# A two-layer hybrid decoder step: five weight matrices stored tile by tile in HBM

## What was changed

The host stores `w_ada`, `ffn_w_gu`, `ffn_w_down`, `w_in` and `w_out` tile by tile: column tile first, then partition, then the row blocks of that partition. What a partition gets of a tile was eight rows of 128 floats, 512 B each, a matrix row's length apart or more; it is now one stretch of 8 x 128 floats, 4 KB (3 KB for the down tiles of six row blocks). The last 68 columns of `w_in` become an array of their own with tiles of 68 columns. The loads name the same slots in the same order with the same waits, and every other engine's program is unchanged.

```diff
--- before.py
+++ after.py
@@ -472,10 +472,11 @@
             sp.wait_ge(cleared.sem, 1)
             with sp.Fori(0, DEPTH) as l:
 
-                def rows(ap):
-                    return ap.rearrange("a (c p) n -> p (a c) n", p=P)
-
-                ada, w_in, w_out = (layer_of(a[n], l) for n in ("w_ada", "w_in", "w_out"))
+                def tile_of(ap, m, k0=0, k1=DC, cols=P):
+
+                    return ap[:, bass.ds(m, 1), :, k0 * cols:k1 * cols].rearrange("a b p (c n) -> p (a b c) n", n=cols)
+
+                ada, w_in, w_in_last, w_out = (layer_of(a[n], l) for n in ("w_ada", "w_in", "w_in_last", "w_out"))
 
                 def piece(ph, u, n, src):
 
@@ -490,7 +491,7 @@
 
                     with sp.Fori(start, start + (rounds or ph.rounds)) as u:
                         for n in range(RING):
-                            piece(ph, u, n, rows(src[:, :, bass.ds(u * (RING * P) + (first + n) * P, P)]))
+                            piece(ph, u, n, tile_of(src, u * RING + (first + n)))
 
                 def ffn_loads(f, gu_ph, dn_ph, between):
                     gu = layer_of(a["ffn_w_gu"], l)[:, f]
@@ -498,15 +499,13 @@
                     with sp.Fori(0, U_GU) as u:
                         for n in range(RING):
 
-                            piece(gu_ph, u, n,
-                                  rows(gu[:, :, bass.ds(u * (2 * P) + (n // 2) * P + (n % 2) * D_FF, P)]))
+                            piece(gu_ph, u, n, tile_of(gu, u * 2 + (n // 2 + n % 2 * FC)))
                     between()
                     with sp.Fori(0, DC // 2) as u:
                         for n in range(2 * len(DN_K)):
                             m, j = divmod(n, len(DN_K))
-                            k0 = sum(DN_K[:j]) * P
-                            piece(dn_ph, u, n,
-                                  rows(dn[:, k0:k0 + DN_K[j] * P, bass.ds(u * (2 * P) + m * P, P)]))
+                            k0 = sum(DN_K[:j])
+                            piece(dn_ph, u, n, tile_of(dn, u * 2 + m, k0, k0 + DN_K[j]))
 
 
                 sp.wait_ge(vec_free.sem, vec_free.at(l, 0))
@@ -523,7 +522,7 @@
                         sp.dma_start(gates[half:half + HD, g, b // 2, half:half + HD],
                                      layer_of(a[name], l)[:, b].rearrange("a i j -> (a i) j")).then_inc(gate_full.sem, 16)
                 pieces(IN, w_in)
-                piece(IN, PC // RING, 0, rows(w_in[:, :, PC * P:IN_COLS]))
+                piece(IN, PC // RING, 0, tile_of(w_in_last, 0, cols=LAST))
                 key_loads(sp, True, l, 0)
 
                 sp.wait_ge(rope_done.sem, rope_done.at(l, 8))
@@ -1628,6 +1627,14 @@
     return np.ascontiguousarray(np.swapaxes(a, lead, lead + 1))
 
 
+def in_tiles(w, cols=P):
+
+    *lead, k, n = w.shape
+    w = w.reshape(*lead, k // P, P, n // cols, cols)
+    w = np.moveaxis(w, -2, len(lead))
+    return np.ascontiguousarray(np.swapaxes(w, -3, -2)).reshape(*lead, n // cols, P, k // P * cols)
+
+
 OUTS = {"yT": (P, DC, T), "kT": (DEPTH, P, T), "vT": (DEPTH, P, T), "kiT": (DEPTH, HD, T),
         "convT": (DEPTH, P, LC, 3 * NC_), "hT": (DEPTH, P, LC, NC_)}
 
@@ -1656,7 +1663,9 @@
             .reshape(DEPTH, POOL, P, PAGE // 2)], axis=3),
         "v_cache": i["cache_v"].reshape(DEPTH, POOL, PAGE, P),
     }
-    arrays |= {k: i[k] for k in ("w_ada", "ffn_w_gu", "ffn_w_down", "w_in", "w_out", "lru_wa", "lru_wx")}
+    arrays |= {k: in_tiles(i[k]) for k in ("w_ada", "ffn_w_gu", "ffn_w_down", "w_out")}
+    arrays |= {"w_in": in_tiles(i["w_in"][:, :, :PC * P]), "w_in_last": in_tiles(i["w_in"][:, :, PC * P:], LAST)}
+    arrays |= {k: i[k] for k in ("lru_wa", "lru_wx")}
     nc = bacc.Bacc("TRN2", target_bir_lowering=False, num_devices=1)
     arrays = {k: np.ascontiguousarray(v) for k, v in arrays.items()}
     a = {k: nc.dram_tensor(k, v.shape, mybir.dt.from_np(v.dtype), kind="ExternalInput").ap() for k, v in arrays.items()}
```

## What the kernel has to compute

```python
def layer_forward(x, c, ...):
    mod = (c @ w_ada_l + b_ada_l).reshape(c.shape[0], N_MOD, -1)      # w_ada: 1024 x 9216
    sh1, sc1, gt1, sh2, sc2, gt2, sh3, sc3, gt3 = [mod[:, m][:, None, :] for m in range(N_MOD)]
    f = swiglu(rms_norm(x, g[0]) * (1 + sc1) + sh1, w_gu[0], w_dn[0])  # w_gu: 1024 x 5632, w_dn: 2816 x 1024
    x = x + 0.5 * gt1 * rms_norm(f, g[1])
    h = rms_norm(x, g[2]) * (1 + sc2) + sh2
    xl, gl, q, k, v, qi, ki, wi = project(h, w_in_l, pos)              # w_in: 1024 x 2116
    ...                                                                # RG-LRU and sparse paged attention
    y = jnp.concatenate([y_lru, y_att], axis=-1) @ w_o                 # w_out: 1024 x 1024
    x = x + gt2 * rms_norm(y, g[3])
    f = swiglu(rms_norm(x, g[4]) * (1 + sc3) + sh3, w_gu[1], w_dn[1])
    x = x + 0.5 * gt3 * rms_norm(f, g[5])
```

## The kernel as it stood

| | before |
|---|---|
| median of 3 runs | 3134.48 us (3130.05 to 3136.38) |
| span of the profiled execution | 3130.2 us |
| TensorE matmul / weight load busy | 87% / 80% |
| VectorE / ScalarE / GpSimd busy | 46% / 25% / 5% |
| DMA, mean over the span | 291.25 MB, 93 GB/s |

### Its profile

The page is one execution under the profiler, slowest core; times in us unless marked ns, Lnnn a source line. Parts: engine busy times, 40 slices in busy tenths (PEclk is TensorE's granted clock), DMA queues, the critical chain, the costliest instruction groups (busy, mean ns, idle before and its releaser), DMA issues.

```text
span 3130.2 us, 57317 instructions
## 1 busy us (share of the span) xinstructions
PE 2713.2 (87%) x21118; PEld 2508.7 (80%) x21118; DVE 1433.0 (46%) x2006; ACT 777.9 (25%) x1076; POOL 158.9 (5%) x299
## 2 busy tenths in 40 slices
PE   5999897987769579999979998979796796799997
PEld 4999796975546569999969997969674566699997
DVE  3333124365799543332243331244648985533312
ACT  2333023220012233322233320232200122333221
POOL 0000001001330000000000000010113200000000
PEclk9999798975555689999969996989655557899998
DMA  6333623312344112322243326233123531133231
GB/s 201 87 87 87 185 87 88 81 41 61 109 148 120 41 54 87 87 86 74 85 143 88 87 86 190 87 83 79 50 61 114 155 101 44 52 87 87 71 93 66
DMA packets 524669, 291.25 MB, mean 93 GB/s; under 512 B 20545, under 2 KB 518882, under 8 KB 524162
## 3 DMA queue, kind: packets, MB, share of 16 engines
q1 hardware_dynamic: 513154, 266.45, 29.2%
q0 software_dynamic: 11392, 23.23, 2.5%
HBM read 285.85 MB, written 3.77 MB: 93 GB/s over the span
## 4 chain that ended last, share of the span: by engine, by line
PE 77%; issue 9%; DVE 7%; DMA 3%; ACT 2%; SPq 2%; DVEq 0%; POOLq 0%; POOL 0%; ACTq 0%
PE ps L595 61%; PE ps L716 4%; PE ps L714 3%; DMA sb_wslot<-w_ada 2%; PE ps L606 2%; PE ps L615 2%; PE ps L578 1%; DVE sb_x L1172 1%; ACT sb_h L877 1%; PE ps L759 1%; PE ps L736 1%; DVE sb_h L1166 1%; PE ps L780 1%; DVE sb_y L1525 1%; PE ps L769 1%
## 5 line engine op out<-in xcount | busy, mean ns | idle before, releaser
L595 PE MATMUL ps<-sb_h_lo,sb_w_hi 128*128 128x272 f32 x3360 | 696.9, 289 | 0.0
L887 ACT ACTIVATE sb_w_hi<-sb_wslot 128x1024 fp32r<-128x1024 f32 (+2 forms) x322 | 332.9, 1036 | 1443.8 <-PE ps L595 1311.8
L1123 DVE TENSOR_TENSOR sb_w_lo_ffn<-sb_wslot,sb_w_hi 128x1024 fp32r<-128x1024 f32 (+1 forms) x272 | 324.0, 1194 | 777.2 <-ACT sb_w_hi L887 776.7
L595 PE MATMUL ps<-sb_h_hi,sb_w_hi 128*128 128x272 f32 x2816 | 585.7, 289 | 31.2 <-DVE sb_h_lo L1150 31.2
L595 PE MATMUL ps<-sb_h_hi,sb_w_lo_ffn 128*128 128x272 f32 x2816 | 585.1, 289 | 0.0
L595 PEld LDWEIGHTS ps<-sb_h_lo,sb_w_hi 128*128 128x128 f32 x3360 | 531.7, 190 | 0.0
L595 PEld LDWEIGHTS ps<-sb_h_hi,sb_w_hi 128*128 128x128 f32 x2816 | 445.8, 189 | 32.3 <-issue 32.3
L595 PEld LDWEIGHTS ps<-sb_h_hi,sb_w_lo_ffn 128*128 128x128 f32 x2816 | 441.9, 190 | 0.0
L595 PE MATMUL ps<-sb_act_hi,sb_w_hi 128*128 128x272 f32 x1408 | 294.6, 290 | 11.1 <-DVE sb_w_lo_ffn L1123 11.1
L595 PE MATMUL ps<-sb_act_lo,sb_w_hi 128*128 128x272 f32 x1408 | 293.8, 290 | 0.0
L595 PE MATMUL ps<-sb_act_hi,sb_w_lo_ffn 128*128 128x272 f32 x1408 | 293.3, 290 | 0.0
(11 more groups left out here) (220 smaller groups left out, 3141.0 us busy)
## 6 DMA issues: line engine op xcount, KB each, us to landing
sb_wslot<-ffn_w_gu SPq DMA_DIRECT2D x176, 512.0 KB, 3.7
sb_wslot<-w_ada SPq DMA_DIRECT2D x144, 512.0 KB, 4.9
sb_wslot<-ffn_w_down SPq DMA_DIRECT2D x64, 512.0 KB, 4.0
sb_wslot<-w_in SPq DMA_DIRECT2D x32, 512.0 KB, 3.8
sb_wslot<-ffn_w_down SPq DMA_DIRECT2D x32, 384.0 KB, 3.3
sb_down<-key_pages POOLq DMA_DIRECT2D x128, 96.0 KB, 2.2
sb_down<-key_pages SPq DMA_DIRECT2D x128, 96.0 KB, 2.0
sb_wslot<-w_out SPq DMA_DIRECT2D x16, 512.0 KB, 3.4
```

Source lines behind the costliest of these rows:

```text
L595: last = mm(ps[:, 2 * pair + b, 0:TH], weights, moving[:, kc, b * TH:(b + 1) * TH], start=first, stop=final)
L887: act_fn(w_hi[s][:, 0:rows, 0:cols], wslot[i][:, 0:rows, 0:cols], ACT.Copy).then_inc(w_hi_done.sem, 1)
L1123: v.tensor_tensor(w_lo[s][:, 0:rows, 0:cols], wslot[i][:, 0:rows, 0:cols], w_hi[s][:, 0:rows, 0:cols].bitcast(F32), ALU.subtract).then_inc ...
```

## Forecast, written ahead of the run

TensorE was taken to carry 77% of the chain, with loading setting much of the pace in 151 us of w_ada stages. 7 x 1.3 + 3 x 2.4 = 16 us plus 2, off 3134.5, gave 3116 us, range 3094 to 3132.

## Timing with the edit

New time over old: 0.9982, so close to no change.

| | before | after |
|---|---|---|
| median of 20 runs | 3133.07 us (3127.33 to 3136.38) | 3126.07 us (3122.17 to 3131.19) |
| ratio to before, 95% interval | | 0.9982 (0.9975 to 0.9988) |
| span of the profiled execution | 3130.2 us | 3126.2 us |

The change made the kernel 7 us, 0.18%, faster. The forecast was 18 us.

What follows compares the result with a forecast made beforehand.

Steps and rivals of the forecast that it cites:

- Where the change acts: Stages streaming w_ada through four slots, 151 us over both layers; other w_ada groups, w_in and w_out hide behind other work.
- The old rate, 291 GB/s while busy: Main queue: 266 MB in 513,154 packets at 29.2% of 16 engines, 28 ns a packet, 291 GB/s while busy.
- The new rate, 350 GB/s: Rate for 4 KB packets, taken as 350 from stores yT against kT, 1,950,000 B in 5.5 us, 354 GB/s.
- A group's wait 1.3 or 2.4 us shorter, by the ratio of the two rates: Ten exposed w_ada groups: seven shrink by 1.3 us, three, at DMA share 0.97, by 2.4; 16 us in all.
- The 2 us for shorter landings at stage starts: At stage starts, shorter landings were to give 2 us more, beside the 16 us from groups.
- What stays, TensorE's 3.5 us of turning: In each group of eight tiles in 332 to 380 us, 3.5 us each of turning and of products stay.
- The other side, large packets colliding in HBM or SBUF: Engines reading rows 4 KB apart collide; rate falls to 250 GB/s, stages grow some 20 us, 3154; slower given 0.05.

## Review

### Why the prediction was right in direction and wrong in size

**The main cause.** The faster packets pay in full only while four loads are under way, and the kernel's ring rarely keeps four under way. In a free flow of w_ada tiles behind the kernel's end, with every engine idle and each slot loaded again as soon as it has landed, four outstanding tiles bring a tile in 1.32 us in the new layout against 1.55 in the old one, 15% less. With three outstanding it is 1.68 against 1.71, 2% less, and with two 2.18 against 2.37, 8% less. The kernel has four slots, but each is held by TensorE for 1.1 us and only then issued again by SyncE, and at a group's end the ring stands still while TensorE turns the group for 3.5 us. Counted from issue and landing of every w_ada load in the four exposed stages, from the first issue to the last landing, 2.60 loads were under way on average before and 2.64 after, and all four only 13% and 15% of the time (88% and 91% in the free flows with four). These stages of loading took 134.7 us before and 128.2 after, 5% less, between what the free flows gain with two and with three outstanding. The kernel's 4 KB packets took 179 to 187 ns in the mean, as in the free flow with three outstanding (185), not 162 as with four. SyncE's waits say the same. In 14 to 50 us it waited 13.4 us for TensorE to give slots back before, 16.1 us after (us in total, times, longest); in 332 to 376 us 15.6 and 18.7:

```profile
SPq L148 <- PE ps L606: 13.4, 13, 3.3
...
SPq L148 <- PE ps L606: 15.6, 13, 3.3
```

```profile
SPq L148 <- PE ps L605: 16.1, 14, 3.4
...
SPq L148 <- PE ps L605: 18.7, 13, 3.4
```

Most of what the packets could have saved turned into longer waiting for a free slot and into slow packets at the engines' restarts.

**Where the change acts: right.** The prediction said that only the stages that stream w_ada are exposed. With w_ada alone in the new layout the kernel took 3125.4 us, as with all five (3126.1). In the profiles, which differ by 4.0 us, the four stretches between runs of FFN products gave back 4.8 (212.6 to 207.7 us).

**The old rate, 291 GB/s while busy: wrong.** It was the bytes moved over the busy share, as if a share of 1 were the most there is. An engine's 512 B packets overlap; alone, with four tiles outstanding, the old layout moved 346 GB/s at a share of 1.15. A stretch of six microseconds in the trace of before could have told, with share 1.10 at 329 GB/s (last two columns), as 291 can't be a ceiling where 329 was moved:

```profile
334.00:340.00 6.00, 2.48 (x48) 1.56 (x48) 0.00 (x0) 0.00 (x0) 0.00 (x0) 0.79 1.10 329
```

**The new rate, 350 GB/s: wrong both ways.** It was taken from two stores. 4 KB packets moved 411 GB/s in the free flow with four outstanding, and 296 in the first w_ada stage.

**A group's wait 1.3 or 2.4 us shorter, by the ratio of the two rates: the step that failed.** The sum took four tiles at 291 and at 350 GB/s (7.2 and 6.0 us, which is 1.2 and not 1.3) off each of seven groups, and twice that off three. Even with the rates that the free flows reached, 346 and 411 GB/s, these terms would be 1.0 us (2.1 MB in 6.1 and 5.1) and 1.9 us, 12.7 us in the sum. Measured, a group's wait shrank by 0.34 us, from 6.15 to 5.81. The prediction read a DMA share of 0.97 and 0.91 as a full queue, one whose pace is the packets' pace. At 286 and 271 GB/s the two stages ran at 83% and 78% of the 346 that the old layout could move; after, at 296 and 271, at 72% and 66% of 411. The gain expected in rate went into idle engines. The 2 us for shorter landings at stage starts had no row behind them: a tile loaded alone in the FFN landed 0.3 us sooner (3.4 for 3.7 us), and the first product of the first stage began 0.06 us sooner.

**What stays, TensorE's 3.5 us of turning: right here, but no law.** It was 3.52 us after as before. With only an eighth of each w_ada tile loaded it took 1.94, at a granted clock of 0.97 where it had been 0.50.

**The other side, large packets colliding in HBM or SBUF: didn't happen.** With neighbouring partitions' parts 288 KB apart instead of 4 KB the kernel took 3123.4 us, ratio to before 0.9972 (0.9960 to 0.9983), and the mean packet was as long, 182 to 189 ns.

**Left open.** Larger packets alone are enough for the gain: with 4 KB packets and the parts of a tile 288 KB apart it was all there (the 3123.4 us above). Whether a tile in one stretch gains something with 512 B packets is not settled: the ratio was 0.9992 (0.9983 to 1.0001), while the one profile shows the four stretches at 208.0 us, almost as short as after the change. That TensorE's hold is what keeps the loads under way below four is shown in part. With a shorter hold (0.66 for 1.08 us a tile) and a short turning, 2.9 loads were under way instead of 2.6, and the kernel took 3094.2 us in the old layout and 3092.7 in the new one, 39 and 33 us less than with the full work. With 2.9 under way the layout's gain did not grow (4.7 us between the profiles of the lighter kernels, 4.8 with the full work), which fits the small gain of the free flow with three. No run had four under way inside the kernel; a fifth slot was not tried. Why two outstanding gain more than three, and which engine was slow when a tile came late, isn't shown.

### What to carry to other kernels

Before pricing a faster DMA pattern, measure what the old one moves when nothing holds it back, and take the rate in GB/s from the busiest few microseconds rather than from the busy share, which can pass 1. Then count the transfers that are really outstanding: the sum of their times from issue to landing, over the length of the stage. Here that was 2.6 with four slots, and larger packets bought 5% of the stages' loading time where the free flow with four gained 15%. Where the count is below the slots, price the larger packets at that count, and price beside them what would raise it: a slot that comes back sooner, or one slot more (not tried here).

### What the runs showed of the hardware

- 4 KB packets took 159 ns at the median with few or many outstanding, but the mean went from 162 ns (four 512 KB loads outstanding) to 185 (three) and 208 (two). In the FFN stretches, where each tile is loaded alone, 85% of the packets in the first 0.25 us of a tile were over 175 ns, and under 1% after 1.5 us, with TensorE, VectorE and ScalarE busy all along. So packets are slow at a start, not beside computing engines. 512 B packets stayed at 27 to 28 ns in the mean in all these.
- The Trainium skill, page "DMA: Bandwidth & Descriptors", section "Specifications", has line rate from 512 B per transfer up. The free flows differ: 346 GB/s at 512 B and 411 at 4 KB with four loads outstanding; the measurement decides. The same page's section "Bandwidth" rates efficiency by the size of a whole DMA, measured there on loads that GpSimd issues, and wants 1 MiB for at least three quarters of peak; here 512 KB loads issued by SyncE moved 411 GB/s when four were outstanding and 312 with three, so with the size the same it was the number under way that counted.
- In the old layout twelve outstanding loads moved less than four (314 against 346 GB/s), in the new one a little more (420 against 411). No run here shows why.
- TensorE's clock went with the waits for loads. While TensorE waited for full tiles, busy 10.0 of 13 us, its granted clock was 0.50 (1.2 GHz) in 344 to 357 us and a group's turning took 3.51 us; with tiles an eighth as large, busy 10.5 of 12 us, it was 0.97 (2.4 GHz nearly throughout) and the turning took 1.94. So of the 63 us that went with seven eighths of w_ada, part was clock and not transfer. Ahead of about 54 us the profile of the kernel before has no record of the clock, and its 1.00 for 14 to 50 us stands beside products that took as long as those at 0.50 (1.08 us for 16).
